# Weight blocks in quarters and eight input buffers at the start of a hybrid decoder step

**Profile.** The page is one execution under the profiler, slowest core; times in us unless marked ns, Lnnn a source line. Parts: engine busy times, 40 slices in busy tenths (PEclk is TensorE's granted clock), DMA queues, the critical chain, the costliest instruction groups (busy, mean ns, idle before and its releaser), DMA issues.

```text
span 1926.0 us, 27025 instructions; the slowest of 8 cores (1919.8 to 1926.0 us)
## 1 busy us (share of the span) xinstructions
PE 1799.0 (93%) x10124; PEld 953.7 (50%) x10124; DVE 785.6 (41%) x1242; ACT 530.1 (28%) x899; POOL 117.6 (6%) x133
## 2 busy tenths in 40 slices
PE   3888879989999999999999999999999999998996
PEld 2345434444444456655555656565656555544442
DVE  5545512461274351141515151515151515186666
ACT  4545413463471141000000000010100000026786
POOL 1001112120110000000000000000000000000000
PEclk9889989999999999999999999999999999999998
DMA  8930283506645524424242424334342434244212
GB/s 223 214 112 34 99 186 110 110 12 137 142 98 154 84 46 91 88 45 88 44 88 44 88 50 83 61 71 72 61 87 50 84 58 77 50 104 90 70 49 110
DMA packets 26198, 171.56 MB, mean 89 GB/s; under 512 B 3156, under 2 KB 4564, under 8 KB 13144
## 3 DMA queue, kind: packets, MB, share of 16 engines
q0 software_dynamic: 13248, 108.94, 32.3%
q1 hardware_dynamic: 12816, 60.90, 9.0%
q10 hardware_dynamic: 8, 0.01, 0.0%
HBM read 259.90 MB, written 18.87 MB: 145 GB/s over the span
## 4 chain that ended last, share of the span: by engine, by line
PE 80%; DMA 6%; DVE 5%; ACT 5%; issue 4%; DVEq 0%; ACTq 0%; POOL 0%; POOLq 0%; SPq 0%
PE pf L483 79%; ACT arena L445 3%; DVE arena L455 2%; DVE arena L463 1%; DMA arena<-xp 1%; DMA arena<-w_pg 1%; PE pb L493 1%; DMA arena<-xm 1%; DMA sso<-arena 1%; DMA arena<-st 1%; ACT L476 1%; ACT L445 1%; DMA arena<-w_al 1%; DVE arena L727 1%; DVE arena L452 0%
## 5 line engine op out<-in xcount | busy, mean ns | idle before, releaser
L483 PE MATMUL pf<-arena 128*128 128x384 bf16 (+4 forms) x9352 | 1754.2, 352 | 78.3 <-ACT arena L449 16.4
L483 PEld LDWEIGHTS pf<-arena 128*128 128x128 bf16 (+1 forms) x9352 | 904.3, 99 | 905.9 <-issue 117.6
L455 DVE TENSOR_TENSOR arena<-pf,arena 128x512 f32<-128x512 f32 (+3 forms) x641 | 419.4, 661 | 844.6 <-PE pf L483 774.9
L445 ACT ACTIVATE arena<-pf 128x384 bf16<-128x384 f32 (+4 forms) x310 | 159.2, 526 | 997.7 <-PE pf L483 980.6
L445 ACT ACTIVATE arena<-arena 128x512 f32<-128x512 f32 (+7 forms) x131 | 144.3, 1108 | 149.9 <-DVE arena L455 86.7
L455 DVE TENSOR_TENSOR arena<-arena 128x512 f32<-128x512 f32 (+6 forms) x139 | 101.1, 744 | 57.3 <-ACT arena L445 23.6
L463 DVE SCALAR_TENSOR_TENSOR arena<-arena 128x2048 bf16<-128x2048 f32 (+3 forms) x67 | 118.2, 1775 | 5.0 <-DVE arena L478 1.2
L449 ACT COPY arena<-pb 128x1024 bf16<-128x1024 bf16 x71 | 69.8, 1001 | 94.9 <-PE pb L493 94.8
L493 PE MATMUL pb<-arena 128*128 128x128 bf16 x772 | 60.3, 231 | 33.6 <-ACT arena L449 9.5
L184 POOL DMA_DIRECT2D arena<-w_f x55 | 29.0, 528 | 1018.7 <-PE pf L483 1015.8
L459 POOL TENSOR_TENSOR arena<-arena 128x1024 f32<-128x1024 f32 x30 | 66.3, 2213 | 356.3 <-ACT arena L449 226.4
(11 more groups left out here) (27 smaller groups left out, 88.8 us busy)
## 6 DMA issues: line engine op xcount, KB each, us to landing
arena<-w_f POOLq DMA_DIRECT2D x44, 1024.0 KB, 10.1
arena<-w_f POOLq DMA_DIRECT2D x11, 2048.0 KB, 14.7
arena<-xm SPq DMA_DIRECT2D x18, 1024.0 KB, 8.0
arena<-w_tok POOLq DMA_DIRECT2D x8, 2048.0 KB, 18.4
y<-arena SPq DMA_DIRECT2D x18, 512.0 KB, 2.8
arena<-xp SPq DMA_DIRECT2D x8, 1024.0 KB, 13.5
arena<-st SPq DMA_DIRECT2D x16, 512.0 KB, 4.6
sso<-arena SPq DMA_DIRECT2D x16, 512.0 KB, 2.9
```

The costliest lines, as they stand in the source:

```text
L445: S.op("act", lambda: nc.scalar.activation(out=out, in_=in_, func=func, **kw), reads=reads, writes=writes, cost=c_act(n, ptr) + (0.17 if " ...
L455: S.op("dve", lambda: nc.vector.tensor_tensor(out=out, in0=a, in1=b, op=op), reads=reads, writes=writes, cost=c_dve(n, rate))
L483: ins = nc.tensor.matmul(o, lhsT=l, rhs=r, start=st, stop=sp_)
```

**Timings so far.**

| | before |
|---|---|
| median of 3 runs | 1927.8 us (1926.95 to 2220.32) |
| profiled execution | 1927.42 us, span 1926.0 us |
| TensorE busy | 1799.0 us, 93% |
| VectorE, ScalarE, GpSimd busy | 41%, 28%, 6% |
| mean DMA rate | 89 GB/s |
| queue of the weight transfers | 13248 packets, 108.94 MB, 32.3% of 16 engines |
| queue of the other transfers | 12816 packets, 60.90 MB, 9.0% |

**Computes.**

```python
a = rmsnorm(h, g_mix)
z = a @ w_in
q, k, v, r, alow, u, vg = split_cols(z, IN_SIZES)
log_a = log_sigmoid(alow @ w_a2 + b_a) / GLA_TAU
o, s_new = gla_recurrence(q * GLA_DK ** -0.5, k, v, log_a, s0)
o = rmsnorm(o, g_gla_norm) * silu(r)
vn = layernorm(gelu(vg), g_gmlp_ln, b_gmlp_ln)
m = rmsnorm(chunk_spatial_gate(gelu(u), vn, w_s, b_s), g_gmlp_out)
h = h + concatenate([o, m]) @ w_out
gate, up = split_cols(rmsnorm(h, g_ffn) @ w_ffn_in, (D_FF, D_FF))
h = h + (silu(gate) * up) @ w_ffn_out
h = h + rmsnorm(p @ w_ple, g_ple) * sigmoid(rmsnorm(h, g_ple_gate) @ w_ple_gate)
y = rmsnorm(h, g_final)
```

**Change tried.** Weight blocks are laid out in HBM as quarters, each [128, 2048], and one transfer moves a block as four pieces of 2048 elements per partition. The xp tiles get eight buffers (in the scratch region and ring slots 3, 1 and 2), and the xm tiles four of them. g_mix comes in one transfer, first on SyncE's queue. The four W_k chunks wait for xp tiles 1, 3, 5 and 6. The scheduler's DMA_RATE is 3.2e5 in place of 3.9e5, an early square root is put on ScalarE, and identf, grow and onerow move from ring slot 1 to the region of apT.

```diff
-DMA_RATE = 3.9e5
+DMA_RATE = 3.2e5
...
-    w_tok = din("w_tok", [8, 128, 16, 512])
+    w_tok = din("w_tok", [8, 4, 128, 2048])
...
-    w_out = din("w_out", [4, 128, 16, 512])
+    w_out = din("w_out", [4, 4, 128, 2048])
...
-    w_f1 = din("w_f1", [2 * NFB, 2, 128, 16, 256])
-    w_f2 = din("w_f2", [NFB, 128, 4, D])
-    w_ple = din("w_ple", [128, 2, D])
+    w_f1 = din("w_f1", [2 * NFB, 2, 2, 128, 2048])
+    w_f2 = din("w_f2", [NFB, 4, 128, D])
+    w_ple = din("w_ple", [2, 128, D])
...
-    w_pg = din("w_pg", [4, 128, 16, 512])
+    w_pg = din("w_pg", [4, 4, 128, 2048])
...
-            S.dma("pool", t, src, writes=[b], key=ring_key[i], after=after)
+            S.dma("pool", t.rearrange("p (q k) n -> p q (k n)", q=4), src.rearrange("q p n -> p q n"), writes=[b],
+                  key=ring_key[i], after=after)
...
-        m1 = RING[1].mark()
-        identf, r_ = RING[1].T([128, 128], F32)
+        m1 = RA.mark()
+        RA.l = RA.lo + 8192
+        identf, r_ = RA.T([128, 128], F32)
...
+        S.op("dve", lambda: nc.vector.memset(pcol, 1.0), writes=[Bpcol], cost=0.1, boost=5000.0)
...
-        m3 = RING[3].mark()
-        for i in range(4):
-            t_, r_ = (MI if i < 2 else RING[3]).T([128, D], F32)
+        for i in range(8):
+            t_, r_ = (MI, RING[3], RING[1], RING[2])[i // 2].T([128, D], F32)
...
-        for c in range(4):
-            S.dma("act", grow[32 * c:32 * c + 1, :], g_mix[c * 512:(c + 1) * 512].unsqueeze(0), writes=[Bgrow[c]], boost=5000.0 - c)
+        S.dma("sp", grow[0:128:32, :], g_mix.rearrange("(c n) -> c n", c=4), writes=[Bgrow], boost=9000.0)
         px = []
-        for n_ in range(4):
-            px.append(xload(xp, porder[n_], 4))
+        for n_ in range(8):
+            px.append(xload(xp, porder[n_], 8, 5000.0 - n_))
             if n_ == 1:
-                S.dma("sp", wa2b, w_a2b, writes=Bwa2)
-        Wk, BWk = win_ch(0, w_k, "k", [[px[2][1]], [px[2][1]], [px[3][1]], [px[3][1]]])
+                S.dma("sp", wa2b, w_a2b, writes=Bwa2, boost=4998.5)
+        S.op("act", lambda: nc.scalar.activation(out=pcol[:, 0:1], in_=pcol[:, 0:1], func=AF.Sqrt, bias=EPS, scale=1.0), reads=[Bpcol],
+             writes=[Bpcol], cost=1.5, boost=5000.0)
+        Wk, BWk = win_ch(0, w_k, "k", [[px[1][1]], [px[3][1]], [px[5][1]], [px[6][1]]])
...
-        for n_ in range(4, 8):
-            px.append(xload(xp, porder[n_], 4))
...
-                x_, Bx_ = xload(xm, t, 2)
+                x_, Bx_ = xload(xm, t, 4)
...
-            S.dma("pool", t3, w_f2[fb], writes=[b], key=ring_key[i])
+            S.dma("pool", t3, w_f2[fb].rearrange("j p n -> p j n"), writes=[b], key=ring_key[i])
```

More of the change, by code:

```diff
@@ L643, in build_nc @@
         xs, Bxs = [], []
-        m3 = RING[3].mark()
-        for i in range(4):
-            t_, r_ = (MI if i < 2 else RING[3]).T([128, D], F32)
+        for i in range(8):
+            t_, r_ = (MI, RING[3], RING[1], RING[2])[i // 2].T([128, D], F32)
             xs.append(t_)
             Bxs.append(S.buf("xs%d" % i, r_))
-        RING[3].release(m3)
+        for i in (1, 2, 3):
+            RING[i].release((RING[i].lo, RING[i].hi))
         sw, Bsw = [], []
@@ L664, in build_nc @@
         BUT = S.bufs(4, "UT", [part(r_, 1024 * i, 1024) for i in range(4)])
+        grow, r_ = RA.T([128, 512], F32)
+        Bgrow = S.buf("grow", r_)
+        onerow, r_ = RA.T([128, 128], F32)
+        Bonerow = S.buf("onerow", r_)
+        RA.release(m1)
         apT, r_ = RA.T([128, 8, 16, 128], BF16)
@@ L669, in build_nc @@
         RC.release((RC.lo, RC.hi))
[L670 to L674, removed]
         dset(onerow, Bonerow, 1.0)
@@ L703, in build_nc, with xload @@
         xcnt = [0]
-        def xload(src, row, nbuf):
+        def xload(src, row, nbuf, boost=0.0):
             i = xcnt[0] % nbuf
             xcnt[0] += 1
-            S.dma("sp", xs[i], src[row * 128:(row + 1) * 128, :], writes=[Bxs[i]])
+            S.dma("sp", xs[i], src[row * 128:(row + 1) * 128, :], writes=[Bxs[i]], boost=boost)
             return xs[i], Bxs[i]
@@ L733, in build_nc @@
         porder = [4, 5, 6, 7, 0, 1, 2, 3]
-        for c in range(4):
-            S.dma("act", grow[32 * c:32 * c + 1, :], g_mix[c * 512:(c + 1) * 512].unsqueeze(0), writes=[Bgrow[c]], boost=5000.0 - c)
+        S.dma("sp", grow[0:128:32, :], g_mix.rearrange("(c n) -> c n", c=4), writes=[Bgrow], boost=9000.0)
         px = []
-        for n_ in range(4):
-            px.append(xload(xp, porder[n_], 4))
+        for n_ in range(8):
+            px.append(xload(xp, porder[n_], 8, 5000.0 - n_))
             if n_ == 1:
-                S.dma("sp", wa2b, w_a2b, writes=Bwa2)
-        Wk, BWk = win_ch(0, w_k, "k", [[px[2][1]], [px[2][1]], [px[3][1]], [px[3][1]]])
+                S.dma("sp", wa2b, w_a2b, writes=Bwa2, boost=4998.5)
+        S.op("act", lambda: nc.scalar.activation(out=pcol[:, 0:1], in_=pcol[:, 0:1], func=AF.Sqrt, bias=EPS, scale=1.0), reads=[Bpcol],
+             writes=[Bpcol], cost=1.5, boost=5000.0)
+        Wk, BWk = win_ch(0, w_k, "k", [[px[1][1]], [px[3][1]], [px[5][1]], [px[6][1]]])
         bg_ = [nextpf() for _ in range(4)]
         MM([(bg_[c][0][:], onerow[32 * c:32 * c + 1, :], grow[32 * c:32 * c + 1, :], True, True) for c in range(4)],
-           [Bonerow] + Bgrow, [x[1] for x in bg_], 2.0)
+           [Bonerow, Bgrow], [x[1] for x in bg_], 2.0)
         for c in range(4):
@@ L1262, in ld_f1 @@
             for v in range(2):
-                S.dma("pool", t4[:, v, :, :], w_f1[u, v], writes=[bb[v]], key=f1key[i - 1][v])
+                S.dma("pool", t4[:, v, :, :].rearrange("p (q k) n -> p q (k n)", q=2), w_f1[u, v].rearrange("q p n -> p q n"), writes=[bb[v]],
+                      key=f1key[i - 1][v])
             f1[u] = (t4, bb)
@@ L1387, in build_nc @@
         Bwple = S.buf("wple", r_)
-        S.dma("pool", wple, w_ple, writes=[Bwple])
+        S.dma("pool", wple, w_ple.rearrange("a p n -> p a n"), writes=[Bwple])
         gpl, r_ = MI.T([128, D], F32)
@@ L1488 @@
     blocks = lambda w, n: np.ascontiguousarray(w.reshape(16, 128, -1, n).transpose(2, 1, 0, 3))
+    quart = lambda w: np.ascontiguousarray(w.reshape(4, 4, 128, -1, 512).transpose(3, 0, 2, 1, 4)).reshape(-1, 4, 128, 2048)
     wa2b = np.zeros((128, 128), np.float32)
@@ L1492 @@
         wa2b[32 * c + 16] = f(b_a).reshape(512)[c * 128:(c + 1) * 128]
-    wf1 = f(w_ffn_in).reshape(16, 128, 2, 2 * NFB, 256)
+    wf1 = f(w_ffn_in).reshape(2, 8, 128, 2, 2 * NFB, 256)
     shared = {
         "g_mix": f(g_mix).reshape(D), "w_q": blocks(win[:, 0:512], 128), "w_k": blocks(win[:, 512:1024], 128),
-        "w_tok": blocks(np.concatenate([win[:, 1024:3072], win[:, 3088:5136]], axis=1), 512),
+        "w_tok": quart(np.concatenate([win[:, 1024:3072], win[:, 3088:5136]], axis=1)),
         "w_al": np.ascontiguousarray(win[:, 3072:3088].reshape(16, 128, 16).transpose(1, 0, 2)),
@@ L1500 @@
         "b_sT": np.ascontiguousarray(np.concatenate([bsT, np.tile(bsT[0:8], (16, 1))], axis=1)),
-        "g_gout": f(g_gmlp_out).reshape(1024), "w_out": blocks(f(w_out).reshape(D, D), 512), "g_ffn": f(g_ffn).reshape(D),
-        "w_f1": np.ascontiguousarray(wf1.transpose(3, 2, 1, 0, 4)),
-        "w_f2": np.ascontiguousarray(f(w_ffn_out).reshape(NFB, 4, 128, D).transpose(0, 2, 1, 3)),
-        "w_ple": np.ascontiguousarray(f(w_ple).reshape(2, 128, D).transpose(1, 0, 2)),
-        "g_ple": f(g_ple).reshape(D), "g_pg": f(g_ple_gate).reshape(D), "w_pg": blocks(f(w_ple_gate).reshape(D, D), 512),
+        "g_gout": f(g_gmlp_out).reshape(1024), "w_out": quart(f(w_out).reshape(D, D)), "g_ffn": f(g_ffn).reshape(D),
+        "w_f1": np.ascontiguousarray(wf1.transpose(4, 3, 0, 2, 1, 5)).reshape(2 * NFB, 2, 2, 128, 2048),
+        "w_f2": f(w_ffn_out).reshape(NFB, 4, 128, D),
+        "w_ple": f(w_ple).reshape(2, 128, D),
+        "g_ple": f(g_ple).reshape(D), "g_pg": f(g_ple_gate).reshape(D), "w_pg": quart(f(w_ple_gate).reshape(D, D)),
         "g_fin": f(g_final).reshape(D),
```

**After the run.** Change in run time: -1.3%.

The changed kernel takes 1902.5 us (median of four runs, 1899.9 at the lowest) against 1927.4 us before: ratio 0.9867, 95% interval 0.9845 to 0.989, so 25 us are gone. Profiled execution: 1899.92 us, span 1898.2 us. In the second and third sets of experiments some cores often ran at a lower granted clock and took longer; the runs and cores quoted there kept 0.976 or more.

The account below looks back on a forecast made before the run. The prediction took transfers to bound the kernel at the start: 6 us from an earlier last xp tile plus 16 us from the xm wait made 22 us off 1927.8, about 1906 us, range 1887 to 1924 us.

Parts of the forecast that it names:

- all of it in the first 150 us: Whole kernel: a small gain, all at the start, where transfers bound the kernel; 22 us off 1927.8.
- The step that failed: Start, xm tiles: they take buffers freed long before, so the 17.25 us xm wait mostly goes; counted as 16 us.
- a risk only: Exposed weight loads: pieces half as long make them slower; with two value-projection blocks waiting some 20 us each, 1968 us.
- The term for the xp tiles: Start: with eight buffers all xp loads are issued at once, so the last tile lands some 6 us earlier.
- The FFN hides its weight loads: From 700 to 1700 us: TensorE is busy 999.78 of 1000 us, so whatever quarters do to weight transfers stays hidden.
- The early load of the gain g_mix: Start: an earlier g_mix counts nothing, because the wait for w_al, to 13.12 us, stays.

**Why the prediction was right in time and stage, and half wrong in the cause.**

**What was predicted, and what came.** A gain of 22 us, to 1906 us, all of it in the first 150 us: 16 us because four buffers in place of two would end a wait of 17.25 us for a tile of the core's own rows (xm), and 6 us because eight buffers in place of four would bring the last tile of the preceding rows (xp) in earlier. 25 us came, to 1902.5 us. Most of it lies at the start, as forecast: the last products of the first stage begin at 89.4 us in place of 108.9, so about 20 us are there. But "all of it in the first 150 us" was wrong: 5 more are gained between 220 us and the first FFN weight load. That the sum came out 3 us from the measured gain is luck: the new buffers alone gave 7 us, and 14 us hang on the quarters, which the sum left out.

**The main cause.** The quarters of one weight, w_tok (value and gate projections), carry 14 of the 25 us, through the size of its packets. These weights and the x and state tiles run on two DMA queues that share the same engines, and where both had work the queues took turns packet by packet (50 packets to 50, and with quarters 85 to 88). As a whole block of a partition a w_tok packet took 1.60 us of an engine, an x packet 0.34 us, so while a w_tok load ran the x tiles got 17.5% of the engines' time. In quarters a w_tok packet takes 0.41 us, and the tiles got 45.9%. In the later stage that loads the sample states, the state tiles' share beside w_tok rose from 9.0% before to 34.1% after. With the quarters undone, and nothing else, the kernel took 1916.3 us: ScalarE stood 8.42 us on an xm tile, with a decay behind it that TensorE needed, and TensorE stood 12.91 us in the stage of the states. With only w_tok in four pieces, laid out in HBM as before, it took 1901.4 us (one run; 22 cores of four runs took 1886.3 to 1899.4 us, against 1902.9 to 1916.5 without quarters). So it is the size of that one weight's packets, not the order in HBM nor the other weights.

What the Trainium skill says fits the rows: its page "DMA: Bandwidth & Descriptors", section "Queues, rings and completion order", states that a DMA engine goes round its queues one packet at a time, a packet being typically 9 to 17 descriptors.
**The step that failed.** The prediction counted 16 us for four xm buffers, reasoning that a tile whose buffer is free early is there early. With the new buffers alone the kernel took 1921.8 us, 7 us off, and ScalarE waited 11.88 us for an xm tile that had been issued 54.3 us before it landed. The step saw that the DMA engines were full, but did not ask how their time is divided while a weight load runs beside the tile. It also counted the quarters as a risk only: pieces half as long (for w_tok they are a quarter) would make loads slower. They do cost their own queue something (33.9 to 37.7% of the engines' time against 32.3 to 32.7%), but what they change is the other queue's share.

**The buffers are still part of it.** With the quarters kept but four xp and two xm buffers, the kernel took 1914.3 us (one run); with only the xm buffers put back to two, the cores took some 6 us longer on average. Quarters alone, on the kernel before, gave 10 us and moved the products at the start by only 1.5 us. So a larger share helped only a tile that was already issued, and an early issue helped little without the larger share; the parts overlap and don't add up to 25.

**The term for the xp tiles.** Six us were counted because the last xp tile would land earlier. It landed 13 us earlier, at 39.1 us in place of 52.4; yet with four xp buffers again, and the W_k loads moved behind them, the kernel took the same 1902.5 us, the tile landing at 35.0 us. So beside the rest of the change the eight buffers themselves gave nothing. An early last tile was not enough either: with the new buffers alone it landed at 38.5 us, and only 7 us were gained.

**What held.** The FFN hides its weight loads: from 700 to 1700 us TensorE was busy 997.45 of 1000 us after, 999.78 before. The early load of the gain g_mix counts nothing, though not for the reason given (a wait for the weight w_al): with g_mix put back the first transposes came at 19.0 us in place of 15.2, and the kernel took 1897.6 to 1901.9 us. The new constant of the scheduler, which the prediction left out, is worth 6 us through the order of instructions alone (1908.3 us with the old one).

**What stays open.** How the 12 us of the buffers split between earlier issue and the order that the scheduler then finds, and what the ties of W_k and the early square root do.

**What to carry to other kernels.**

When a small transfer on the critical path runs beside a bulk load on another queue, read the packets and shares of both queues in that stretch, and choose a stretch in which both have work throughout. If they take turns by packet, the longer packet has the engines, and cutting the bulk load into shorter pieces can help the other transfer; here that cost the bulk queue little (32.3% of the engines' time before, 36.2% after) and gave 14 us. Issue the small transfer early as well: here the new buffers alone gave 7 us and the pieces alone 10, of 25 for the whole change. A mean DMA rate says nothing of how it is divided.

**What was not expected of the hardware.**

The turns are one packet each however unequal the packets are: 50 packets of 16 KB written held the engines 83.5% of the time against 17.5% for 50 x packets. Nor was it expected that 2.2 times the packets would cost the weight queue so little: 36.2% of the engines' time in the changed kernel's profile (33.9 to 37.7% in the other runs with quarters) against 32.3% before.
